# Gate/up of two dense layers as 2x2 block products, with stationary tokens and three loads moved

## The chip, the core and the metric

The kernel runs on one core of a Trainium2 chip. The metric is the device time of one execution in microseconds (us). Engines are named as the profile names them: PE multiplies matrices (PEld is its loading of stationary operands), DVE is the vector engine, ACT the activation engine, POOL the general one, and SP issues nearly all DMAs, in its program's order.

## What is computed

Two transformer blocks run one after the other on 256 tokens of width 1024, in f32. Each has two layers, so four in all, numbered L = 0 to 3. A layer is a modulation vector (a product of one or two condition vectors with a 1024 x 6144 matrix), a token mixer, and a feed-forward part. The feed-forward part of layers 0, 2 and 3 is a dense SwiGLU of hidden width 2816; in layer 1 it is a mixture of eight experts. Layers 2 and 3 use the 256 tokens, and layer 2 another 256 context tokens beside them.

```python
def swiglu(h, w_gate, w_up, w_down):
    return (jax.nn.silu(h @ w_gate) * (h @ w_up)) @ w_down

mod = cond @ ada_w[l] + ada_b[l]            # 6 x 1024 numbers a layer
x = x + gate_m * (mixed @ w_out[l])
h = rms_norm(x, ffn_norm_g[l]) * (1.0 + scale_f) + shift_f
x = x + gate_f * swiglu(h, ffn_w_gate, ffn_w_up, ffn_w_down)
```

## The kernel before

**Gate/up.** `ffn(L, T)` stands once for each engine; T is the number of 128-token tiles (2 in layers 0 and 3, 4 in layer 2). Gate and up weights come in 11 loads of 2 MB, each 256 gate and 256 up columns for all 1024 inputs (8 chunks k of 128). In layers 0 and 3 the first two loads, the cover, are taken with the tokens stationary, since not all tokens are ready yet (L1600). The other nine go through L1674 as plain products: 128 weight columns are stationary, the 256 tokens move past, 8 chunks of k, for gate and up and for two column halves. That is 32 products of 128x128 by 128x256 a load; each f32 product is two MATMUL instructions in the trace. ACT applies silu (L2343), DVE multiplies gate and up (L3166) into `ffT`, and the down product (L1753, in layer 3 L1715) reads `ffT`.

**Layer 2** does its 20 column steps as 2x2 block products already: `pair_products` on PE (L1633), `pair_silu` on ACT, `pair_sums` and `weight_sums` on DVE. Tokens and k are halved, DVE makes sums of token blocks and of weight blocks, PE makes seven products of 4 chunks in place of eight, and DVE puts the results together with additions. The sums of step p+1 (`weight_sums`) are in DVE's program in the middle of step p, and one of them overwrites a weight block in the ring. Layer 3's down product has the same form (`hidden_pair`, `down_weights`).

**Modulation loads.** In layer 0's feed-forward part the modulations of layers 1 and 2 are computed beside it. A modulation load (M, n) is 2 MB, named by the layer M that it serves. DVE multiplies it by the condition (`vector_mods`, L2533 and L2537) and adds it to a sum; a load for layer 1 takes four instructions over 1024 columns, one for layer 2 eight. When DVE is through it gives the ring slot back (semaphore `freed`). After every fourth load PE adds up the partitions (`mods_sum`, L994), and waits for that load's slot to be given back first. `GU_MODS` and `DOWN_MODS` list which loads ride with which gate/up and down load. Four half loads of 1 MB, for a late gate of layer 0, are multiplied by PE (`half_load`, L1022).

**The ring.** In layers 0 and 1 all loads share five ring slots of 2 MB (`sb_weights0` to `sb_weights4`) in turn. SP goes through one list: gate/up load, its modulation loads, a half load where there is one, next gate/up load. Before each load it waits for the slot's last user (`claim`); nothing behind it in the list is issued meanwhile. A gate/up load's slot is given back by PE after its last product, a modulation load's by DVE. In layer 3 four slots are in use and no modulation loads.

**End of the experts.** The results of the last experts are fetched back by ACT's DMAs into one buffer, `y_back`, in four turns (`bring_back`), and DVE adds them to x (`add_back`, L3290) between rounds of the last expert.

## Time and profile before

| | |
|---|---|
| time, median of 3 | 2699.82 us (2698.61 to 2701.79) |
| the profiled execution | 2701.39 us, span 2698.7 us, mean granted clock 0.992 |
| PE busy | 2626.2 us, 97% of the span |
| DVE, ACT, POOL busy | 1027.1, 449.6, 43.8 us |
| layer 0 gate/up, nine plain loads | 173.75 to 310.04 us |
| layer 0 down | 311.48 to 392.15 us |
| layer 3 gate/up, nine plain loads | 2496.08 to 2624.7 us |

Times of rows are in us from the start of the span. A row of a timeline is a run of instructions of one line: start, time to its end, engine, line, operation, tile written <- tiles read, shapes, count, and in brackets the idle time ahead of it with the line that ended it. SPq rows are SP's DMA issues.

### The profile page before, as it was taken

How to read it: one execution, taken by the hardware profiler on the slowest of the kernel's cores; microseconds unless marked ns; L12 is line 12 of the kernel's file. 1: busy time of each engine (PE TensorE's matmuls, PEld its weight loads, DVE VectorE, ACT ScalarE, POOL GpSimd, SP SyncE). 2: the span in 40 equal slices, each digit the busy share in tenths (PEclk: the TensorE clock that was granted, in tenths of full speed). 3: DMA queues.
4: the chain of work that ended last, by engine and by line, in shares of the span. 5: the costliest groups of instructions: out<-in, count | busy, mean ns of one | idle time of the engine just before them, and what ended most of it. 6: DMA issues, size and time to landing. Idle time of an engine off the chain costs nothing.

```text
span 2698.7 us, 42182 instructions
## 1 busy us (share of the span) xinstructions
PE 2626.2 (97%) x18832; PEld 1433.4 (53%) x18832; DVE 1027.1 (38%) x2083; ACT 449.6 (17%) x963; POOL 43.8 (2%) x74
## 2 busy tenths in 40 slices
PE   7999999999999999999999998999999999989998
PEld 4568647433433434334334445558886445554883
DVE  3533457211110110210124768646675422273034
ACT  1110011200000100000013434321110023332000
POOL 0000000001001001000000000000000000000000
PEclk9999999999999999999999999999999999999999
DMA  8979865699999999999972440024253341113541
GB/s 315 326 255 328 321 218 187 230 389 404 414 410 409 409 405 411 402 409 406 407 305 94 181 145 21 33 94 156 104 176 149 126 159 63 66 61 117 163 149 71
DMA packets 230885, 639.98 MB, mean 237 GB/s; under 512 B 14980, under 2 KB 97160, under 8 KB 205032
## 3 DMA queue, kind: packets, MB, share of 16 engines
q1 hardware_dynamic: 227624, 628.92, 61.7%
q0 software_dynamic: 2496, 6.19, 0.6%
q8 instruction: 150, 2.46, 0.4%
q10 hardware_dynamic: 576, 2.10, 0.2%
q14 instruction: 39, 0.32, 0.0%
HBM read 632.31 MB, written 6.95 MB: 237 GB/s over the span
## 4 chain that ended last, share of the span: by engine, by line
PE 91%; DVE 4%; DMA 2%; SPq 2%; ACT 1%; issue 1%; DVEq 0%; ACTq 0%
PE banks L1867 21%; PE banks L1886 11%; PE banks L1674 9%; PE banks L1633 9%; PE banks L1753 8%; PE banks L1336 6%; PE banks L1394 6%; PE banks L1233 3%; PE banks L1600 3%; PE banks L1715 2%; PE banks L1193 2%; PE banks L966 1%; DMA sb_weights<-ada_w 1%; SPq L717 1%; PE banks L1102 1%; DVE sb_gate_bc L2915 1%
## 5 line engine op out<-in xcount | busy, mean ns | idle before, releaser
L1867 PE MATMUL banks<-sb_weights,sb_arena 128*32 128x512 f32 (+1 forms) x3840 | 364.3, 539 | 0.2 <-ACT sb_arena L2393 0.2
L1867 PEld LDWEIGHTS banks<-sb_weights,sb_arena 128*32 128x32 f32 x3840 | 129.3, 110 | 231.1 <-issue 210.8
L1674 PE MATMUL banks<-sb_hT,sb_weights 128*128 128x256 f32 x1152 | 251.2, 380 | 0.4 <-ACT sb_arena L2312 0.4
L1674 PEld LDWEIGHTS banks<-sb_hT,sb_weights 128*128 128x128 f32 x1152 | 218.3, 190 | 33.1 <-issue 2.9
L3365 DVE TENSOR_TENSOR sb_hT<-sb_hT,banks 128x256 f32<-128x256 f32 (+1 forms) x96 | 53.6, 558 | 472.2 <-ACT sb_hT L2419 410.9
L1753 PE MATMUL banks<-sb_weights,sb_arena 128*128 128x512 f32 x528 | 229.4, 594 | 1.5 <-ACT sb_gate_bc L2028 1.5
L1867 PE MATMUL banks<-sb_arena 128*32 128x512 f32 (+1 forms) x2304 | 219.8, 539 | 0.0
L1886 PE MATMUL banks<-sb_weights,sb_hT 128*32 128x512 f32 (+1 forms) x2240 | 184.2, 488 | 4.3 <-DVE sb_hT L3365 4.3
L1753 PEld LDWEIGHTS banks<-sb_weights,sb_arena 128*128 128x128 f32 x528 | 99.5, 190 | 125.8 <-issue 123.9
L1336 PE MATMUL banks<-sb_weights,sb_hT 128*128 128x512 f32 (+1 forms) x400 | 162.4, 563 | 1.4 <-ACT sb_mod_rows L2143 1.4
L2419 ACT ACTIVATE sb_hT<-banks 128x256 f32<-128x256 f32 (+1 forms) x96 | 34.3, 357 | 772.6 <-PE banks L1867 770.6
L1394 PE MATMUL banks<-sb_hT,sb_weights 128*128 128x512 f32 (+1 forms) x384 | 154.9, 557 | 0.0
L1867 PEld LDWEIGHTS banks<-sb_arena 128*32 128x32 f32 x2304 | 77.6, 110 | 137.6 <-issue 126.1
L2537 DVE SCALAR_TENSOR_TENSOR sb_mixT<-sb_weights,sb_cond,sb_mixT 128x1024 f32<-128x1024 f32 x112 | 136.8, 1278 | 25.0 <-DMA sb_weights<-w_mod 24.5
L1886 PEld LDWEIGHTS banks<-sb_weights,sb_hT 128*32 128x32 f32 x2240 | 75.4, 111 | 111.0 <-issue 83.8
L2537 DVE SCALAR_TENSOR_TENSOR sb_arena<-sb_weights,sb_cond,sb_arena 128x1024 f32<-128x1024 f32 x98 | 122.3, 1278 | 3.5 <-DMA sb_weights<-w_mod 3.3
L1336 PEld LDWEIGHTS banks<-sb_weights,sb_hT 128*128 128x128 f32 x400 | 75.5, 192 | 79.1 <-issue 77.5
L1633 PE MATMUL banks<-sb_hT,sb_weights 128*128 128x256 f32 x480 | 113.6, 379 | 0.0
L1394 PEld LDWEIGHTS banks<-sb_hT,sb_weights 128*128 128x128 f32 x384 | 72.0, 190 | 72.9 <-issue 69.8
L1886 PE MATMUL banks<-sb_arena,sb_hT 128*32 128x512 f32 (+1 forms) x1344 | 110.0, 486 | 0.0
L3395 DVE TENSOR_TENSOR sb_arena<-banks,sb_gate_bc 128x512 f32<-128x512 f32 x8 | 5.5, 691 | 262.1 <-PE banks L1886 262.1
L1633 PEld LDWEIGHTS banks<-sb_hT,sb_weights 128*128 128x128 f32 x480 | 91.0, 190 | 14.4 <-issue 2.3
(374 smaller groups left out, 2791.3 us busy)
## 6 DMA issues: line engine op xcount, KB each, us to landing
sb_weights<-moe_w_gate SPq DMA_DIRECT2D x70, 1024.0 KB, 15.0
sb_weights<-moe_w_up SPq DMA_DIRECT2D x70, 1024.0 KB, 18.8
sb_weights<-moe_w_down SPq DMA_DIRECT2D x70, 1024.0 KB, 17.5
sb_weights<-w_mod SPq DMA_DIRECT2D x48, 1024.0 KB, 6.9
sb_weights<-w_ffn_in SPq DMA_DIRECT2D x44, 1024.0 KB, 7.7
sb_arena<-moe_w_gate SPq DMA_DIRECT2D x42, 1024.0 KB, 15.2
sb_arena<-moe_w_up SPq DMA_DIRECT2D x42, 1024.0 KB, 19.8
sb_arena<-moe_w_down SPq DMA_DIRECT2D x42, 1024.0 KB, 18.2
```

The costliest lines, as they stand in the source:

```text
L1193: mm = pe.matmul(psum[:, out_bank(L, n, t), :], mixT[:, k, t * P:(t + 1) * P], ring[w[n]][:, k, :], start=(k == 0), stop=(k == 4))
L1233: mm = pe.matmul(psum[:, out_bank(L, n, t), :], mixT[:, k, t * P:(t + 1) * P], ring[j[n]][:, k, :], start=(k == first), stop=(k == last))
L1336: mm = pe.matmul(dst[:, cols], hT[:, k, t * P:(t + 1) * P], ring[j][:, k, cols], start=(k == 0), stop=(k == KC - 1))
L1394: mm = pe.matmul(dst, ring[j][:, k, h * P:(h + 1) * P], hT[:, k, 0:w], start=(k == 0), stop=(k == KC - 1))
L1600: mm = pe.matmul(psum[:, n, :], hT[:, k, t * P:(t + 1) * P], ring[js[b]][:, k, :], start=(k == 0), stop=(k == KC - 1))
L1633: mm = pe.matmul(psum[:, bank, half], weights[k], tokens[k], start=(start and k == 0), stop=(k == 3), skip_group_check=not start)
L1674: mm = pe.matmul(dst, ring[j][:, k, lo:lo + P], hT[:, k, 0:T * P], start=(k == 0), stop=(k == KC - 1))
L1715: return pe.matmul(psum[:, PAIR_BANK[m], :], a, w, start=first, stop=last)
L1753: mm = pe.matmul(psum[:, bank, :], ffT[:, 8 * kb + k, t * P:(t + 1) * P], ring[j][:, k, :], start=(kb == 0 and k == 0), stop=(kb == 2 and ...
L1867: mm = pe.matmul(psum[32 * q:32 * q + 32, expert_bank(u, g), 0:2 * w], ex_hT[:, half * GROUPS + g, k, :], wts[:, q, :, :, :], start=(k == ...
L1886: return pe.matmul(psum[32 * q:32 * q + 32, bank, 0:at.stop - at.start], ex_ff[:, lo:lo + GROUP], slot_k1024[j][:, k % 4, at], start=(k == ...
L2537: ins = STT(acc, w, by, acc, ALU.mult, ALU.add)
```

## The change

1. The nine loads of layers 0 and 3 become nine steps of the block form that layer 2 has, 256 columns each (`PAIR_STEPS = {0: 9, 2: 20, 3: 9}`). Tokens are stationary now (128 x 128) and 256 weight columns move, so a step is seven products of 4 chunks, 28 in place of 32. The hidden values come out by token; PE turns them back with four transposes a step (`turn_hidden`), one step later, and ACT copies them to `ffT` (`copy_hidden`).
2. DVE makes four weight sums a step (`weight_sums`), each over 4x256 columns, and six additions and multiplications of 256 columns (`pair_sums`).
3. Layer 0's modulation loads (1, 9), (1, 10) and (1, 11) go to the down stage, and two places of gate/up stay empty. In DVE's program the loads now stand behind `pair_sums(p)` of a step. The late half loads are taken a little later within a step.
4. Layer 3: the down stage's sums are spread anew (`hidden_pair`, `down_weights`), with a new buffer for the first.
5. `y_back` has two buffers, and the four fetches come in two pairs. `final_norm_g` is loaded in layer 1.

The core of the diff:

```diff
-GU_MODS = {0: [[], [(1, 0), (1, 1)], [(1, 2)], [(1, 3)], [(1, 4)], [(1, 5)], [(1, 6)], [(1, 7)],
-               [(1, 8)], [(1, 9)], [(1, 10), (1, 11)]],
+GU_MODS = {0: [[], [(1, 0), (1, 1)], [(1, 2)], [(1, 3)], [], [(1, 4)], [(1, 5)], [(1, 6)], [(1, 7)], [], [(1, 8)]],
...
-DOWN_MODS = {0: [[(2, n)] for n in range(4)], 2: [[(3, n)] for n in range(7, 12)]}
+DOWN_MODS = {0: [[(1, 9), (1, 10)], [(1, 11), (2, 0)], [(2, 1)], [(2, 2), (2, 3)]], 2: [[(3, n)] for n in range(7, 12)]}
...
-PAIRS = 20
+PAIR_STEPS = {0: 9, 2: 20, 3: 9}
+PAIRS = sum(PAIR_STEPS.values())
...
-        y_back = view(15360, D)
+        y_back = [view(15360, D), view(14080, D)]
...
+                def turn_hidden(p):
+
+                    pe.wait_ge(hb_done, hidden + 4 + p + 1)
+                    if p:
+                        pe.wait_ge(cover_copied, c.up(cover_copied))
+                    for h in range(2):
+                        for t in range(TX):
+                            tr = transpose(psum[:, 6, (TX * h + t) * P:(TX * h + t + 1) * P], pair_hb[:, t, h * P:(h + 1) * P])
+                    tr.then_inc(cover_turned, 1)
...
+                            still, moving = (weights[k], tokens[k]) if T == 4 else (tokens[k], weights[k])
...
+                    elif T == 2:
+                        turn_hidden(p - 1)
+                    pe.wait_ge(pair_copied, added + 2 * p + 1)
...
+                def copy_hidden(p):
+
+                    act.wait_ge(cover_turned, c.up(cover_turned))
+                    at = 2 * (p + 2) * T * P
+                    act.activation(arena[:, at:at + 512], psum[:, 6, :], ACT.Copy).then_inc(cover_copied, 1)
...
+                    j, use = gu_at[L, cover_loads(T) + (p // 2 if T == 4 else p)]
+                    if T == 2 or p % 2 == 0:
                         dve.wait_ge(landed_of(L)[j], 32 * use)
...
+                elif L in PAIR_STEPS:
+                    if L == 0:
+                        vector_mods(1, slice(0, 1))
+                    for p in range(PAIR_STEPS[L]):
+                        pair_sums(p)
+                        for n in range(HALF if L == 3 and p < PAIR_STEPS[L] - 1 else 0):
+                            if (HALF + n) // 2 - 2 == p - 1:
+                                hidden_pair(n)
+                        if L == 0:
...
+                            vector_mods(p + 1, slice(1, None) if p == 0 else slice(None))
...
-                        if last and r in (2, 4, 6, 8):
-                            bring_back(r // 2 - 1)
+                        if last and r in (2, 5):
+                            for n in range(2):
+                                bring_back(2 * (r // 3) + n)
```

What this does to the order of instructions is seen at three places of layer 0's gate/up stage. The loads after the cover are called load 2 to load 10 here, and step p uses load p+2.

On DVE, before, from the end of modulation load (1, 0) in slot 3 on: the gate/up product (L3166) and the four instructions of each modulation load.

```order
L2537 SCALAR_TENSOR_TENSOR sb_mixT<-sb_weights3,sb_cond,sb_mixT 128x1024 [waits sums_linked] x2
L3166 TENSOR_TENSOR sb_arena<-sb_arena,banks 128x256 [waits silu_done]
L2537 SCALAR_TENSOR_TENSOR sb_mixT<-sb_weights4,sb_cond,sb_mixT 128x1024 [waits freed3,landed4]
L2537 SCALAR_TENSOR_TENSOR sb_mixT<-sb_weights4,sb_cond,sb_mixT 128x1024
L2537 SCALAR_TENSOR_TENSOR sb_mixT<-sb_weights4,sb_cond,sb_mixT 128x1024 [waits sums_linked] x2
L3166 TENSOR_TENSOR sb_arena<-sb_arena,banks 128x256 [waits silu_done]
L2537 SCALAR_TENSOR_TENSOR sb_mixT<-sb_weights1,sb_cond,sb_mixT 128x1024 [waits freed4,landed1]
L2537 SCALAR_TENSOR_TENSOR sb_mixT<-sb_weights1,sb_cond,sb_mixT 128x1024
L2537 SCALAR_TENSOR_TENSOR sb_mixT<-sb_weights1,sb_cond,sb_mixT 128x1024 [waits sums_linked] x2
L3166 TENSOR_TENSOR sb_arena<-sb_arena,banks 128x256 [waits silu_done] x2
```

The same place after, from the end of (1, 0) on; L3095 to L3100 are the weight sums, L3123 to L3144 the additions of a step, L2612 the modulation loads (1, 1) and (1, 2).

```order
L2612 SCALAR_TENSOR_TENSOR sb_mixT<-sb_weights3,sb_cond,sb_mixT 128x1024 [waits sums_linked] x2
L3123 TENSOR_TENSOR sb_gate_bc<-sb_gate_bc,banks 128x256 [waits pair_copied]
L3095 TENSOR_TENSOR sb_xn<-sb_weights3 128x1024 [waits landed3]
L3096 TENSOR_TENSOR sb_weights3<-sb_weights3 128x4x256
L3098 TENSOR_TENSOR sb_xn<-sb_xn,sb_weights3 128x1024 [waits weight_sums_made]
L3100 TENSOR_TENSOR sb_hT<-sb_weights3,sb_xn 128x4x256 [waits weight_sums_made]
L3129 TENSOR_TENSOR sb_gate_bc<-sb_gate_bc,banks 128x256 [waits silu_done]
L3136 TENSOR_TENSOR sb_gate_bc<-sb_gate_bc,banks 128x256 [waits pair_added,dve_link,gu_done]
L3137 TENSOR_TENSOR sb_gate_bc<-sb_gate_bc 128x256
L3138 TENSOR_TENSOR sb_gate_bc<-sb_gate_bc,banks 128x256
L3142 TENSOR_TENSOR sb_arena<-sb_gate_bc 128x256 [waits dve_link]
L3144 TENSOR_TENSOR sb_arena<-sb_gate_bc 128x256 [waits silu_done]
```

```order
L2612 SCALAR_TENSOR_TENSOR sb_mixT<-sb_weights4,sb_cond,sb_mixT 128x1024 [waits freed3,landed4]
L2612 SCALAR_TENSOR_TENSOR sb_mixT<-sb_weights4,sb_cond,sb_mixT 128x1024
L2612 SCALAR_TENSOR_TENSOR sb_mixT<-sb_weights4,sb_cond,sb_mixT 128x1024 [waits sums_linked] x2
L3123 TENSOR_TENSOR sb_gate_bc<-sb_gate_bc,banks 128x256 [waits pair_copied]
L3095 TENSOR_TENSOR sb_mixT<-sb_weights0 128x1024 [waits landed0]
L3096 TENSOR_TENSOR sb_weights0<-sb_weights0 128x4x256
L3098 TENSOR_TENSOR sb_mixT<-sb_mixT,sb_weights0 128x1024 [waits weight_sums_made]
L3100 TENSOR_TENSOR sb_hT<-sb_weights0,sb_mixT 128x4x256 [waits weight_sums_made]
```

The modulation load in slot 4 stood behind one product, with no wait for a landing but its own; now it stands behind a whole step, whose weight sums wait for load 3 in slot 3, and the next step's for load 4 in slot 0.

On SP, before, from load 3 on (half loads are 128x1024, modulation loads 128x2048).

```order
L770 DMA sb_weights3<-ffn_w_gate 128x8x256 [waits freed3]
L771 DMA sb_weights3<-ffn_w_up 128x8x256
L752 DMA sb_weights4<-ada_w 128x2048 [waits freed4]
L752 DMA sb_weights4<-ada_w 128x2048
L770 DMA sb_weights0<-ffn_w_gate 128x8x256 [waits freed0]
L771 DMA sb_weights0<-ffn_w_up 128x8x256
L752 DMA sb_weights1<-ada_w 128x2048 [waits freed1]
L752 DMA sb_weights1<-ada_w 128x2048
L761 DMA sb_weights2<-ada_w 128x1024 [waits freed2]
```

And after, from the same load on.

```order
L796 DMA sb_weights3<-ffn_w_gate 128x8x256 [waits freed3]
L797 DMA sb_weights3<-ffn_w_up 128x8x256
L778 DMA sb_weights4<-ada_w 128x2048 [waits freed4]
L778 DMA sb_weights4<-ada_w 128x2048
L796 DMA sb_weights0<-ffn_w_gate 128x8x256 [waits freed0]
L797 DMA sb_weights0<-ffn_w_up 128x8x256
L787 DMA sb_weights1<-ada_w 128x1024 [waits freed1]
L787 DMA sb_weights1<-ada_w 128x1024
L796 DMA sb_weights2<-ffn_w_gate 128x8x256 [waits freed2]
L797 DMA sb_weights2<-ffn_w_up 128x8x256
```

In both, load 4 (slot 0) is behind a modulation load that waits for slot 4. Load 5 was behind one that waits for slot 1 and a half load; it is now behind the half load, which takes slot 1.

On PE, before: the end of load 4, the sum over the partitions (L994), the half load.

```order
L1674 MATMUL banks<-sb_hT,sb_weights0 128x256 [waits hb_done]
L1674 MATMUL banks<-sb_hT,sb_weights0 128x256 x15
L994 MATMUL banks<-sb_mixT,sb_sum_sel 32x512 [waits freed4]
L994 MATMUL banks<-sb_mixT,sb_sum_sel 32x512 x3
L1022 MATMUL banks<-sb_weights2,sb_cond 32x256 [waits landed2]
L1022 MATMUL banks<-sb_weights2,sb_cond 32x256 x7
L1674 MATMUL banks<-sb_hT,sb_weights3 128x256 [waits hb_done,landed3]
```

And after: the end of step 2 (load 4), the sum (L1021), the half load (L1049) and the start of step 3.

```order
L1674 MATMUL banks<-sb_hT 128x256 [waits pair_added]
L1674 MATMUL banks<-sb_hT 128x256 x3
L1674 MATMUL banks<-sb_weights0,sb_arena 128x256 x4
L1021 MATMUL banks<-sb_mixT,sb_sum_sel 32x512 [waits freed4]
L1021 MATMUL banks<-sb_mixT,sb_sum_sel 32x512 x3
L1049 MATMUL banks<-sb_weights1,sb_cond 32x256 [waits landed1]
L1049 MATMUL banks<-sb_weights1,sb_cond 32x256 x7
L1674 MATMUL banks<-sb_weights2,sb_hT 128x256 [waits hb_done,landed2]
```

The sum still waits for slot 4, that is for (1, 3); DVE's program now has (1, 3) behind the additions of step 2, whose last product is the one just ahead of the sum.

## Rows read from the trace of the kernel before

**Rows 1.** The page, part 4: shares of the chain that ended last.
```profile
PE 91%; DVE 4%; DMA 2%; SPq 2%; ACT 1%; issue 1%; DVEq 0%; ACTq 0%
```

**Rows 2.** Timeline of PE, layer 0's gate/up stage.
```profile
173.75 7.07 PE L1674 MATMUL banks<-sb_hT,sb_weights 128*128 128x256 f32 x32
180.66 1.04 PE L966 MATMUL banks<-sb_ident,sb_arena 128*128 128x128 f32 x8
181.53 7.07 PE L1674 MATMUL banks<-sb_hT,sb_weights 128*128 128x256 f32 x32
...
189.99 27.89 PE L1674 MATMUL banks<-sb_hT,sb_weights 128*128 128x256 f32 x128 [0.39 <-ACT sb_arena L2312]
217.81 1.07 PE L994 MATMUL banks<-sb_mixT,sb_sum_sel 128*32 128x512 f32 x8
```

**Rows 3.** Timeline of PE, layer 0's down stage.
```profile
311.48 14.00 PE L1753 MATMUL banks<-sb_weights,sb_arena 128*128 128x512 f32 x32 [1.45 <-ACT sb_gate_bc L2028]
...
379.00 1.92 PE L994 MATMUL banks<-sb_mixT,sb_sum_sel 128*32 128x512 f32 x16
...
392.15 3.60 PE L1057 MATMUL banks<-sb_ones 128*128 128x512 f32 x8
```

**Rows 4.** Timeline of DVE, layer 0's gate/up and down stages.
```profile
167.50 0.42 DVE L3061 TENSOR_TENSOR sb_arena<-sb_arena,banks 128x256 f32<-128x256 f32 x1 [6.44 <-ACT sb_arena L2306]
...
174.70 1.41 DVE L2533 TENSOR_SCALAR sb_mixT<-sb_weights,sb_cond 128x1024 f32<-128x1024 f32 x2
176.03 2.47 DVE L2537 SCALAR_TENSOR_TENSOR sb_mixT<-sb_weights,sb_cond,sb_mixT 128x1024 f32<-128x1024 f32 x2
...
181.61 4.86 DVE L2537 SCALAR_TENSOR_TENSOR sb_mixT<-sb_weights,sb_cond,sb_mixT 128x1024 f32<-128x1024 f32 x4
...
326.64 2.74 DVE L2533 TENSOR_SCALAR sb_mixT<-sb_weights,sb_cond 128x1024 f32<-128x1024 f32 x4 [5.99 <-PE banks L994]
329.30 34.14 DVE L2537 SCALAR_TENSOR_TENSOR sb_mixT<-sb_weights,sb_cond,sb_mixT 128x1024 f32<-128x1024 f32 x28
```

**Rows 5.** Timeline of SP's issues, loads 3 and 4.
```profile
178.53 0.38 SPq L770 DMA_DIRECT2D sb_weights<-ffn_w_gate  x1
178.95 0.58 SPq L771 DMA_DIRECT2D sb_weights<-ffn_w_up  x1
186.50 1.27 SPq L752 DMA_DIRECT2D sb_weights<-ada_w  x2
...
189.60 1.04 SPq L771 DMA_DIRECT2D sb_weights<-ffn_w_up  x1
```

**Rows 6.** Weight tiles, SP's issues of load 3: from issue to landing.
```profile
DMA to landing us min/median/max: 5.5/6.7/8.0
```

**Rows 7.** Weight tiles, SP's issues of load 4: from issue to landing.
```profile
DMA to landing us min/median/max: 8.3/9.6/10.8
```

**Rows 8.** Timeline of PE, step 1 of layer 2's block products.
```profile
1814.04 1.89 PE L1633 MATMUL banks<-sb_hT,sb_weights 128*128 128x256 f32 x8
...
1826.13 1.88 PE L1064 MATMUL banks<-sb_arena,sb_ones 128*128 128x512 f32 x4
```

**Rows 9.** Timeline of DVE, end of layer 2's step 0.
```profile
1814.24 0.42 DVE L3050 TENSOR_TENSOR sb_arena<-sb_arena,banks 128x256 f32<-128x256 f32 x1 [1.95 <-PE banks L1633]
...
1815.71 0.42 DVE L3055 TENSOR_TENSOR sb_arena<-sb_arena 128x256 f32<-128x256 f32 x1
```

**Rows 10.** Timeline of DVE, layer 3, first and last of four weight sums.
```profile
2599.03 1.22 DVE L3105 TENSOR_TENSOR sb_mixT<-sb_weights 128x1024 f32<-128x1024 f32 x1
...
2602.55 1.23 DVE L3110 TENSOR_TENSOR sb_mixT<-sb_mixT,sb_weights 128x1024 f32<-128x1024 f32 x1
```

**Rows 11.** Timeline of PE, layer 3's gate/up stage.
```profile
2514.14 110.67 PE L1674 MATMUL banks<-sb_hT,sb_weights 128*128 128x256 f32 x512
```

**Rows 12.** Timeline of PE, last expert of layer 1.
```profile
1360.39 17.01 PE L1886 MATMUL banks<-sb_weights,sb_hT 128*32 128x512 f32 x192 [4.25 <-DVE sb_hT L3365]
```

**Rows 13.** Windows: stretch and length, busy time by engine, granted clock, DMA share, GB/s.
```profile
33.20:36.90 3.70, 0.02 (x1) 0.01 (x1) 3.12 (x12) 3.07 (x9) 0.00 (x0) 0.79 1.06 385
36.90:42.20 5.30, 5.27 (x13) 4.23 (x14) 0.00 (x0) 1.12 (x1) 0.00 (x0) 0.50 1.08 364
```

More of the change, by code:

```diff
@@ L573, in sum_bank @@
         def sum_bank(L, i):
[L575 removed]
+            return 6 if L == 2 else 4 if i < 11 else 0
         def mods_of_mixer(L):
@@ L1622, in turn_cover @@
                     tr.then_inc(cover_turned, 1)
+                def turn_hidden(p):
[6 more added lines that the diff above has]
+                    tr.then_inc(cover_turned, 1)
                 def pair_products(p, j, cc):
-                    gate, up = ([ring[j][:, k, h * GU + cc * P:h * GU + (cc + 1) * P] for k in range(KC)] for h in range(2))
+                    w = P if T == 4 else GU
+                    gate, up = ([ring[j][:, k, h * GU + cc * w:h * GU + (cc + 1) * w] for k in range(KC)] for h in range(2))
                     lo, hi = slice(0, 2 * P), slice(2 * P, 4 * P)
+                    first, second = slice(0, T * P // 2), slice(T * P // 2, T * P)
                     near, far = 2 * (p % 2), 2 * (p % 2) + 1
+                    added, summed_tiles = 2 * steps_before(L), 4 * paired_before(L)
                     def product(bank, half, weights, tokens, start=False):
                         for k in range(4):
-                            mm = pe.matmul(psum[:, bank, half], weights[k], tokens[k], start=(start and k == 0), stop=(k == 3),
+                            still, moving = (weights[k], tokens[k]) if T == 4 else (tokens[k], weights[k])
+                            mm = pe.matmul(psum[:, bank, half], still, moving, start=(start and k == 0), stop=(k == 3),
                                            skip_group_check=not start)
@@ L1639, in pair_products @@
                     tokens = lambda k0, at: [hT[:, k0 + k, at] for k in range(4)]
-                    summed = lambda n: [tok_sums[n][:, k, :] for k in range(4)]
-                    mixed = lambda n: [weight_sum(p, n)[:, k, :] for k in range(4)]
-                    product(near, lo, gate[0:4], tokens(0, lo), True).then_inc(gu_done, 1)
-                    pe.wait_ge(weight_sums_made, 4 * (p + 1))
+                    summed = lambda n: [tok_sums_of[L][n][:, k, :] for k in range(4)]
+                    mixed = lambda n: [weight_sum(L, p, n)[:, k, :] for k in range(4)]
+                    product(near, lo, gate[0:4], tokens(0, first), True).then_inc(gu_done, 1)
+                    pe.wait_ge(weight_sums_made, 4 * (steps_before(L) + p + 1))
                     if p == 0:
-                        pe.wait_ge(tok_sums_made, 4)
+                        pe.wait_ge(tok_sums_made, summed_tiles + 4)
                     tag(product(far, lo, mixed(0), summed(1), True))
@@ L1670, in ffn @@
                             continue
-                        for half, dst in enumerate(ff_banks(u, T)):
+                        if L in PAIR_STEPS:
+                            pair_products(n, j, 0)
+                        for half, dst in enumerate(() if L in PAIR_STEPS else ff_banks(u, T)):
                             lo = half * GU + cc * P
@@ L2340, in ffn @@
                             pair_silu(p)
-                    for u in (2 * b, 2 * b + 1) if b >= loads and T < 4 else ():
+                    elif L in PAIR_STEPS and b >= loads:
+                        pair_silu(b - loads)
+                    for u in (2 * b, 2 * b + 1) if b >= loads and L not in PAIR_STEPS else ():
                         act.wait_ge(gu_done, c.up(gu_done))
                         act.activation(sg[:, u % 2, :], ff_banks(u, T)[0], ACT.Silu).then_inc(silu_done, 1)
-                    if b == loads and T < 4:
+                    if b == loads and L not in PAIR_STEPS:
                         copy_cover()
@@ L3052, in pair_sums @@
                     link(TT(q, q, far[:, hi], ALU.add))
-                    TT(ffT[:, 2 + p, lo], first, q, ALU.mult)
+                    hidden = (ffT[:, 2 + p, lo], ffT[:, 2 + p, hi]) if T == 4 else (pair_hb[:, 0, :], pair_hb[:, 1, :])
+                    if T == 2 and p:
+                        dve.wait_ge(cover_turned, turned_before(L) + 1 + p)
+                    TT(hidden[0], first, q, ALU.mult)
                     dve.wait_ge(silu_done, c.up(silu_done))
-                    TT(ffT[:, 2 + p, hi], second, cross, ALU.mult).then_inc(hb_done, 1)
+                    TT(hidden[1], second, cross, ALU.mult).then_inc(hb_done, 1)
                 for n in range(4):
@@ L3178, in ffn @@
                     dve.wait_ge(gate_ready, c.up(gate_ready))
-                    for s in range(1, 6):
+                    for n in (7, 8):
+                        hidden_pair(n)
+                    down_weights(1)
+                    for n in (9, 10):
+                        hidden_pair(n)
+                    for s in range(2, 6):
                         down_weights(s)
@@ L3375, in expert @@
                             send_rows()
-                        if last and r in (3, 5, 7, 9):
-                            add_back((r - 3) // 2)
+                        if last and r in (5, 8):
+                            for n in range(2):
+                                add_back(2 * (r // 3 - 1) + n)
                         if r == 3 and (scatters or last):
```

164 lines of the change are left out of this document (107 added, 57 removed).

## The prediction, made blind

> **What bounds the kernel now.** I read the chain of waits first: 91% of the span is PE [rows 1], so what is taken off PE counts wherever PE is never kept waiting. Then PE's timeline of layer 0's gate/up stage: plain loads stand one behind the other, 13.95 us each (27.89 us for two), with sums of 1 us between [rows 2]. DVE is half idle there, and a modulation load takes it 4.86 us of each 14 [rows 4]. Last I read SP's issues, since five ring slots serve two kinds of load: SP issues a modulation load at 186.50, the moment DVE gives slot 4 back (181.61 + 4.86) [rows 4, 5]. That link, from DVE's progress to the next landing, is harmless now because DVE is early.
>
> **What the products save.** A step has 28 products in place of 32 of the same size. Layer 2's step, the same seven groups of four, takes 12.09 us from one start to the next [rows 8], so 1.73 us a group. Eight transposes take 0.87 us (180.66 to 181.53) [rows 2], so the four new ones 0.44. A step is 12.5 us. In layer 3 a plain load takes 13.83 us (110.67 us for 512 instructions, 64 a load) [rows 11]: 1.3 us less each, 11.7 for nine, less 0.4 for the last transposes behind the stage: **-11.3 us**. Its cover is DVE's time: four weight sums 4.75 us (2599.03 to 2602.55 + 1.23) [rows 10], the close of a step (additions and products) 1.9 us (1814.24 to 1815.71 + 0.42) [rows 9] and two more operations of 0.42, so 7.5 us, and two sums of hidden blocks under 2.5 us; that fits into 12.5. No modulation load rides there, and a slot is given back two steps before DVE asks for its next user, so the loads are there. If that cover failed, each step would cost the landing wait that layer 0 has below.
>
> In layer 0 the same would be nine times 1.4 us, 12.8 us. I don't count on it, for the reason of the next part.
>
> **Where layer 0's loads go.** DVE works in its program's order. (1, 1) now stands behind the whole of step 0, and SP's next entries are a modulation load that needs (1, 1)'s slot and, behind it, load 4. So load 4 can't be issued before DVE has closed step 0 and worked through (1, 1); but the weight sums of step 2, which DVE reaches right after, need load 4. DVE then waits for a landing that it has itself only just let go, and what it owes the step, the hidden values and the next modulation load, stands behind that wait. The circle repeats.
>
> Its prices: a gate/up load alone lands 8.4 us after its first issue (178.53 to 178.95 + 8.0) [rows 5, 6]. A modulation load issued first and the gate/up load queued behind it land 13.9 us after (186.50 to 189.60 + 10.8) [rows 5, 7]. No row has a half load ahead of a gate/up load; it lies between 8.4 and 13.9, and at half the bytes of the modulation load I take the middle, 11.1. After the landing DVE needs 4.75 (weight sums), 2.3 (close, 1.9 and 0.4) and 4.86 (modulation load): 11.9 us.
>
> The ledger, on the clock of the trace. DVE's third cover product still ends at 167.9 [rows 4]; three token sums, a fourth, the weight sums of step 0 and the fourth cover product follow (some 7.7 us), then (1, 0) as now in 3.8 us (174.70 to 176.03 + 2.47): 179.4.
> - Load 3 alone: 179.4 + 8.4 + 11.9 = 199.7, (1, 1) done. PE ends step 0 near 187.
> - Modulation load and load 4: 199.7 + 13.9 + 11.9 = 225.5, (1, 2) done. PE gets load 4 at 213.6, and had ended step 1 near 204.
> - Half load and load 5: 225.5 + 11.1 + 11.9 = 248.5, (1, 3) done. PE stands behind step 2 since about 231, since its sum waits for (1, 3).
> - Now PE leads: sum 1, half load 1, three groups of step 3, 5.2: 255.7; copy and addition 0.8: 256.5; load 6 (in (1, 3)'s slot) landed at 256.9; PE ends step 3 at 263.1. Step 4's first groups to 268.3; load 7, issued at 263.5, lands at 271.9; weight sums, close and (1, 4): 283.8.
> - Modulation load and load 8: +25.8: 309.6. Modulation load, half load and load 9: 13.9 + 2.7 + 11.9 = 28.5: 338.1. Load 10 alone, with 1.6 us for the late gate's columns: 8.4 + 11.9 + 1.6 = 21.9: 360.0, (1, 7) done, for which PE's second sum waits.
> - PE: sum 1, step 8 12.5, then transposes, spread and gate copy, about 4: the down stage starts near **377.5 instead of 311.48: +66 us**.
>
> **The down stage.** (2, 0) uses the same sums as (1, 11), so DVE can begin it only after PE's sum of (1, 8) to (1, 11). That sum stood behind the first down load; now it is behind the third. First three loads 14.0, 14.0 and 10.5 (six of eight chunks) [rows 3], the last transposes 0.4, sum 1: 39.9 us. Then the four loads of (2, n) on DVE, 36.8 us (326.64 to 329.30 + 34.14) [rows 4]: 76.7. PE's last sum, 1.9 us, waits for that, and the last down load with a small turn follows, 11.3 us (379.00 + 1.9 to 392.15) [rows 3]: 89.9 against 80.7 now (311.48 to 392.15), **+9 us**. The three moved loads (4.86 us each) ahead of it cost nothing of their own: DVE has them done before the third load ends.
>
> **PE's clock.** In this trace, after 3.7 us in which PE did next to nothing, the granted clock of its first 5.3 us of work was 0.50, the 1.2 GHz level; that is 2.6 us lost [rows 13]. Most of the new waits are followed by work that DVE's 11.9 us hide. PE sets the pace behind the two sums: two times 2.6, **+5 us**; from 0 to some 30, if all that PE has on the path between 248.5 and 268.3 and after 360.0 (some 28 us) ran at half. The Trainium skill ("TensorE: Matmul & The Clock Gate", section "HAM oscillation — how this bites in real kernels") says that bursts of matmuls parted by waits for a DMA each start at the lower clock. By it every step of this stage would begin at half, which the second rival prices from rows; [rows 13] agrees for one wait.
>
> **The rest.** The two buffers of `y_back` let a fetch land before DVE asks for it. PE's 4.25 us ahead of the last expert's down products [rows 12] go: **-4.3 us**; if the second pair is late, 0. SP's load of `final_norm_g` moves beside other work. ACT gets a copy of 512 columns a step and is mostly idle. Layers 1 and 2 don't change, and later loads start from slots that layer 0 gives back, so a delay of layer 0 goes through to the end.
>
> **The sum.** +66 + 9 + 5 - 4.3 - 11.3 = +64.4 us. The profiled execution took 2701.39 us, 1.6 above the median of 2699.82; the difference is applied to the median: 2764, rounded to **2765 us**.
>
> **Rivals.**
> 1. *The loads are there when DVE asks* (the other side, not slower). It decides at one point: load p+3 landed when DVE begins its weight sums in step p, which needs the slot ahead of it in SP's list free some 14 us earlier. For it: the stage's bytes shrink, and DVE's sum a step, 12.7 us, just about fits PE's 12.5. Against it: the slot is DVE's to give, and comes after the additions that close a step. Price if all hides: 2699.8 - 12.8 - 11.3 - 4.3 = 2671. With the two sums still waiting (7.2 us each, close and modulation load) and the down stage 9 longer: about 2695, which counts as no change.
> 2. *PE cold throughout the stage.* Every step starts after a wait and runs at 1.2 GHz: 25 us a step. Then the steps in which PE leads cost twice (+28 in place of +5), and the others, at 25.8 a round, begin to touch the rim: 2788 to 2800. For it: [rows 13]. Against it: between the waits PE works for 12 us and more on end, and the same row's next stretch is at full clock.
> 3. *Landings cheaper or dearer.* Eight landings are in the ledger; if each is 1.5 us off, since the queue is emptier or another load is on it: 12 us either way, 2753 to 2777. Same mechanism as the forecast.
>
> **How the numbers follow.** The forecast with its spread of landings has 0.84, rival 2 0.09, rival 1 0.07 (0.03 all hidden, 0.04 with sums and down stage). The range takes the landings' 12 us and the clock's term from 0 up to about half of rival 2's: 2745 to 2790; it leaves out most of both rivals and a little of the forecast. A measurement of this kernel can tell about 0.2%, 5.4 us, from no change: faster 0.04, same 0.03, slower 0.93.
>
> **What would show it.** Right: in layer 0's gate/up stage PE waits some 18 us twice, ahead of the sums of (1, 3) and (1, 7), and some 5 to 12 us ahead of steps 2, 6 and 7's loads; DVE's longest waits there are for landings, right at the first weight sum, 10 us and more; the down stage starts near 377 and takes 90 us; layer 3's stage is 11 us shorter with DVE never late; the 4.25 us before the last expert's down products are gone. Wrong: weight sums in layer 0 that start without a wait, or loads issued before the modulation load ahead of them is done.

## The result, and the profile after

The changed kernel takes 2763.64 us (median of 4, 2762.63 to 2764.88) against 2700.16 for the kernel before in the same runs: ratio 1.0235, 95% interval 1.0217 to 1.0253. That is 63.5 us slower; forecast were 2765 and 64.4. The profiled execution took 2762.76 us with a span of 2760.9.

The stages, each from the start of one to the start of the next on PE (us):

| stretch | before | after | difference |
|---|---|---|---|
| layer 0, gate/up: first block product to first down product | 137.73 | 208.52 | +70.8 |
| layer 0, down: to the gap fillers (L1057, L1084) | 80.67 | 89.96 | +9.3 |
| layer 0's end to the end of layer 1's experts | 1001.95 | 996.72 | -5.2 |
| to layer 3's gate/up stage | 1101.98 | 1101.69 | -0.3 |
| layer 3, gate/up | 128.57 | 115.20 | -13.4 |
| layer 3, down, to the end of the span | 74.05 | 74.69 | +0.6 |

With 0.4 us ahead of layer 0's stage these make the 62.2 us between the spans.

First the shares of the chain that ended last, from the page of the changed kernel (part 4; [rows 1] is the same line before), and then PE's waits between 160 and 480 us (what waited, what it waited for; us in all, times, longest):

```profile
PE 81%; DVE 4%; ACT 1%; issue 1%; DMA 0%; SPq 0%; DVEq 0%; ACTq 0%
```

```profile
PE banks L1021 <- DVE sb_mixT L2612: 38.9, 2, 21.0
PE banks L1674 <- DMA sb_weights<-ffn_w_up: 19.5, 3, 7.9
PE banks L1049 <- DMA sb_weights<-ada_w: 6.0, 1, 6.0
PE banks L1812 <- DMA sb_weights<-ffn_w_down: 5.6, 1, 5.6
PE banks L1674 <- DVE sb_hT L3100: 5.5, 4, 2.2
```

The shares of the changed kernel add up to 87% only: its chain is followed back to 354.9 us of the span and no further, so this line can't be set against [rows 1], and the fall from 91% to 81% is no measure of what PE lost. The five rows are one. PE stands 75.5 us: the two sums of modulation loads (L1021) wait 38.9 us for DVE, three gate/up loads and a half load 25.5 us for landings, a down load 5.6 us, and the weight sums (L3100) cost 5.5. In the kernel before, PE's waits in layer 0's gate/up stage came to 0.4 us. Who is late for whom shows on DVE. One round of it, start, length, instruction, and in brackets the idle time before and what ended it:

```profile
194.81 4.87 DVE L2612 SCALAR_TENSOR_TENSOR sb_mixT<-sb_weights,sb_cond,sb_mixT 128x1024 f32<-128x1024 f32 x4
199.60 0.41 DVE L3123 TENSOR_TENSOR sb_gate_bc<-sb_gate_bc,banks 128x256 f32<-128x256 f32 x1
212.96 1.23 DVE L3095 TENSOR_TENSOR sb_mixT<-sb_weights 128x1024 f32<-128x1024 f32 x1 [12.95 <-DMA sb_weights<-ffn_w_up]
...
219.94 4.87 DVE L2612 SCALAR_TENSOR_TENSOR sb_mixT<-sb_weights,sb_cond,sb_mixT 128x1024 f32<-128x1024 f32 x4
```

and SP's issues in the same moments:

```profile
199.71 0.82 SPq L778 DMA_DIRECT2D sb_weights<-ada_w  x2
200.57 0.43 SPq L796 DMA_DIRECT2D sb_weights<-ffn_w_gate  x1
201.05 2.55 SPq L797 DMA_DIRECT2D sb_weights<-ffn_w_up  x1
```

DVE finishes (1, 1) at 199.68 and gives its slot back. SP issues (1, 3) at 199.71 and only then load 4, for which PE had given a slot back with the end of step 0, near 187. DVE has one addition to do (199.60) and then stands 12.95 us, until that load has landed at 212.96. Then come 7 us of step work and 4.87 of (1, 2), which ends at 224.81: the next round. This is the circle of the prediction, row by row.

PE in layer 0's two stages:

```profile
212.98 3.72 PE L1674 MATMUL banks<-sb_weights,sb_hT 128*128 128x256 f32 x8 [7.61 <-DMA sb_weights<-ffn_w_up]
...
249.90 1.93 PE L1021 MATMUL banks<-sb_mixT,sb_sum_sel 128*32 128x512 f32 x8 [20.99 <-DVE sb_mixT L2612]
...
363.61 1.94 PE L1021 MATMUL banks<-sb_mixT,sb_sum_sel 128*32 128x512 f32 x8 [17.89 <-DVE sb_mixT L2612]
...
382.64 14.00 PE L1812 MATMUL banks<-sb_weights,sb_arena 128*128 128x512 f32 x32 [1.18 <-ACT sb_gate_bc L2089]
...
442.50 17.02 PE L1812 MATMUL banks<-sb_weights,sb_arena 128*128 128x512 f32 x32 [5.56 <-DMA sb_weights<-ffn_w_down]
459.45 1.92 PE L1021 MATMUL banks<-sb_mixT,sb_sum_sel 128*32 128x512 f32 x16
...
472.60 3.60 PE L1084 MATMUL banks<-sb_ones 128*128 128x512 f32 x8
```

These answer to [rows 2] and [rows 3]: the down stage starts at 382.64 instead of 311.48 and ends at 472.60 instead of 392.15.

Layer 3's stage (answers to [rows 11]): the start of the first and second step, the spread of the gate between them, and the first down product; then, from the kernel before, the same spread:

```profile
2571.01 1.89 PE L1674 MATMUL banks<-sb_weights,sb_hT 128*128 128x256 f32 x8
...
2584.29 1.88 PE L1091 MATMUL banks<-sb_arena,sb_ones 128*128 128x512 f32 x4
2586.01 1.89 PE L1674 MATMUL banks<-sb_weights,sb_hT 128*128 128x256 f32 x8
...
2686.21 6.17 PE L1765 MATMUL banks<-sb_weights,sb_arena 128*128 128x512 f32 x14
```

```profile
2512.32 1.99 PE L1064 MATMUL banks<-sb_arena,sb_ones 128*128 128x512 f32 x4 [1.39 <-ACT sb_arena L2312]
```

Eight steps take 100.2 us (2586.01 to 2686.21), 12.53 each, against 110.67 for eight plain loads. DVE is never late. The 1.39 us that PE waited ahead of the spread are gone as well.

The last expert of layer 1 (answers to [rows 12]):

```profile
1431.81 20.82 PE L1947 MATMUL banks<-sb_weights,sb_hT 128*32 128x512 f32 x256
1452.45 15.66 PE L1947 MATMUL banks<-sb_arena,sb_hT 128*32 128x512 f32 x192
```

The down products now run through without the wait of 4.25 us.

### The profile page after: what moved, and what is told of

Same layout as the page of the kernel before. It is cut to its first block, busy times and chain, and to the rows that moved or that the text cites. A ratio compares the mean times of both kernels' runs of the same rounds, so it can differ in the third digit from the quotient of the medians.

```text
span 2760.9 us, 42334 instructions
## 1 busy us (share of the span) xinstructions
PE 2620.0 (95%) x18760; PEld 1420.8 (51%) x18760; DVE 1146.5 (42%) x2253; ACT 475.1 (17%) x1017; POOL 43.8 (2%) x74
## 4 chain that ended last, share of the span: by engine, by line
PE 81%; DVE 4%; ACT 1%; issue 1%; DMA 0%; SPq 0%; DVEq 0%; ACTq 0%
PE banks L1928 21%; PE banks L1674 13%; PE banks L1947 10%; PE banks L1812 8%; PE banks L1363 6%; PE banks L1421 5%; PE banks L1260 3%; PE banks L1765 2%; PE banks L1627 2%; PE banks L993 1%; DVE sb_gate_bc L2990 1%; PE banks L1220 1%; PE banks L1144 1%; PE banks L1129 1%; PE banks L1344 1%
## 5 line engine op out<-in xcount | busy, mean ns | idle before, releaser
L2612 DVE SCALAR_TENSOR_TENSOR sb_mixT<-sb_weights,sb_cond,sb_mixT 128x1024 f32<-128x1024 f32 x112 | 136.8, 1279 | 26.3 <-DMA sb_weights<-w_mod 23.6
L1674 PE MATMUL banks<-sb_weights,sb_hT 128*128 128x256 f32 x432 | 108.8, 397 | 19.5 <-DMA sb_weights<-ffn_w_up 19.5
L2612 DVE SCALAR_TENSOR_TENSOR sb_arena<-sb_weights,sb_cond,sb_arena 128x1024 f32<-128x1024 f32 x98 | 122.4, 1279 | 2.9 <-DMA sb_weights<-w_mod 2.6
L1363 PEld LDWEIGHTS banks<-sb_weights,sb_hT 128*128 128x128 f32 x400 | 75.5, 191 | 79.1 <-issue 77.5
L1674 PE MATMUL banks<-sb_hT,sb_weights 128*128 128x256 f32 x480 | 113.6, 379 | 0.0
L1421 PEld LDWEIGHTS banks<-sb_hT,sb_weights 128*128 128x128 f32 x384 | 72.0, 190 | 72.9 <-issue 69.8
L1674 PEld LDWEIGHTS banks<-sb_weights,sb_hT 128*128 128x128 f32 x432 | 85.5, 200 | 37.9 <-DMA sb_weights<-ffn_w_up 21.2
L1674 PEld LDWEIGHTS banks<-sb_hT,sb_weights 128*128 128x128 f32 x480 | 91.0, 190 | 14.4 <-issue 2.3
```

What stands on the lines that cost most here:

```text
L1363: mm = pe.matmul(dst[:, cols], hT[:, k, t * P:(t + 1) * P], ring[j][:, k, cols], start=(k == 0), stop=(k == KC - 1))
L1421: mm = pe.matmul(dst, ring[j][:, k, h * P:(h + 1) * P], hT[:, k, 0:w], start=(k == 0), stop=(k == KC - 1))
L1674: mm = pe.matmul(psum[:, bank, half], still, moving, start=(start and k == 0), stop=(k == 3), skip_group_check=not start)
L2612: ins = STT(acc, w, by, acc, ALU.mult, ALU.add)
```

## The experiments

**The theory**: layer 0 loses by an order, not by work. A gate/up load stands in SP's list behind a modulation load whose slot DVE gives back only right before DVE asks for that gate/up load. **The rivals**: landings too slow for the shorter steps whatever the order; DVE too full (12.7 us of work in a step of 12.5, as the prediction has it); the block products slow with layer 0's tiles.

### DVE's modulation load ahead of the weight sums

```diff
                     TT(cross, cross, far[:, hi], ALU.add).then_inc(pair_added, 1)
+                    if L == 0:
+                        vector_mods(p + 1, slice(1, None) if p == 0 else slice(None))
                     if p + 1 < PAIR_STEPS[L]:
                         weight_sums(p + 1)
...
-                            vector_mods(p + 1, slice(1, None) if p == 0 else slice(None))
```

> The changed kernel with one move: in each of layer 0's steps DVE does the step's modulation load ahead of the next weight sums, not at the end. Instructions, bytes and SP's list stay. My theory (a circle of orders: DVE waits for a landing that it has only just let go): after giving a modulation load's slot back DVE now has 4.75 (weight sums), 2.3 (close) and, after the next cross term, 4.86 (next modulation load) before it asks for the load that is queued behind, some 12.3 us against a landing of 13.9, so a wait of about 2 us in a round is left, most of it beside PE's 12.5. The gate/up stage takes about 132 us in place of 208.5, and the kernel 2763.6 - 76 = 2688; the down stage still takes 90. Rival 1 (the landings are too slow for the shorter steps whatever the order, or the block products with this layer's tiles are slow): the waits for gate/up landings stay at 10 us and more and the time above 2745. Rival 2 (DVE is too full: 12.7 us of work a step and a modulation load now in the way of the weight sums): PE waits 4 us and more a step for weight sums, 2710 to 2725.

Measured: 2690.14 us, ratio 0.9964 (0.995 to 0.9978) to the kernel before. The down stage starts at 310.51 instead of 382.64. Same instructions, same bytes, same list on SP. DVE in this kernel, two rounds:

```profile
197.52 4.87 DVE L2612 SCALAR_TENSOR_TENSOR sb_mixT<-sb_weights,sb_cond,sb_mixT 128x1024 f32<-128x1024 f32 x4
202.30 1.22 DVE L3095 TENSOR_TENSOR sb_mixT<-sb_weights 128x1024 f32<-128x1024 f32 x1
...
211.62 4.87 DVE L2612 SCALAR_TENSOR_TENSOR sb_mixT<-sb_weights,sb_cond,sb_mixT 128x1024 f32<-128x1024 f32 x4
216.40 1.21 DVE L3095 TENSOR_TENSOR sb_xn<-sb_weights 128x1024 f32<-128x1024 f32 x1
```

The weight sums follow the modulation load without a wait. DVE gives a slot back at 202.39 and asks for the gate/up load queued behind it at 216.40: 14.0 us, in which the load lands. Rival 1 is out: the landings are much as they were (the second half of load 4 lands 11.4 us after its issue, in the changed kernel 11.9), and DVE hardly sees them. Two waits of DVE for gate/up loads are left in the stage, 5.2 us together. Rival 3 falls as well: where PE doesn't wait, a group of layer 0's products follows the last by 1.72 us (200.46 to 202.18), as in layer 2's steps [rows 8].

### The next gate/up load ahead of the modulation load, on SP

```diff
-                    mods(with_gu[b])
+                    if L:
+                        mods(with_gu[b])
+                    elif b:
+                        mods(with_gu[b - 1])
```

(and PE skips the slots in the same order.) DVE's order is that of the changed kernel.

> The changed kernel with DVE's order as it is, but SP's list moved: in layer 0's gate/up stage each modulation load stands one place later, behind the next gate/up load. The same circle, broken from its other side: the gate/up load that DVE asks for no longer stands behind an entry that needs DVE's slot. My theory: most waits of DVE for gate/up loads go; some stay where a half load or a slot of the ring holds SP up. About 60 of the 71 us come back: 2763.6 - 63 = 2700, range 2690 to 2715; the down stage still takes 90. Rival (landings too slow, or products slow): above 2745.

Measured: 2703.42 us, ratio 1.001 (1.0001 to 1.002); 60 of the lost 63.5 us come back from the other side of the circle (56.8 of them at the down stage's start, 325.83 in place of 382.64), though 3 less than I had put. PE in this kernel (its lines stand five to seven further down):

```profile
226.11 1.93 PE L1026 MATMUL banks<-sb_mixT,sb_sum_sel 128*32 128x512 f32 x8 [7.85 <-DVE sb_mixT L2619]
...
305.19 1.93 PE L1026 MATMUL banks<-sb_mixT,sb_sum_sel 128*32 128x512 f32 x8 [8.99 <-DVE sb_mixT L2619]
...
325.83 14.00 PE L1819 MATMUL banks<-sb_weights,sb_arena 128*128 128x512 f32 x32 [1.18 <-ACT sb_gate_bc L2096]
```

The two sums still wait, since (1, 3) and (1, 7) still come after the whole step on DVE: the first rival of the prediction has these two waits at 7.2 us each, and they measured 7.85 and 8.99.

### DVE's work taken away, the order left

```diff
+                few = 8 if L == 0 and M == 1 and n < 8 and n % 4 else 1024
-                at = slice(1024 * h, 1024 * (h + 1))
+                at = slice(1024 * h, 1024 * h + few)
```

> The changed kernel, DVE's order and SP's list as they are, but of layer 0's modulation loads (1, 1), (1, 2), (1, 3), (1, 5), (1, 6) and (1, 7) DVE multiplies only 8 of each 1024 columns (some 0.3 us in place of 4.86); the loads still come whole. Layer 1's modulation values are not computed with that, so its routing differs and nothing after layer 0 is compared. It tells whether DVE's work or the circle of orders holds layer 0 up. Circle: every round still has the landing wait of 13.3 us and the 7 us of weight sums and close, and only 4.6 us of each of six rounds goes: (1, 3) done at 236 in place of 249.85, and layer 0's down stage starts at about 355 in place of 382.64 (-27). Rival (DVE is too full, 12.7 us a step against PE's 12.5): without this work DVE is early, PE never waits, and the down stage starts at 300 to 310. The first weight sums of a step still wait 10 us and more for a landing by the one, and don't by the other.

Run once, 2731.89 us; only layer 0 is read from it. The down stage starts at 354.82 (forecast 355):

```profile
354.82 14.00 PE L1812 MATMUL banks<-sb_weights,sb_arena 128*128 128x512 f32 x32 [1.18 <-ACT sb_gate_bc L2089]
```

and on DVE, in the round shown above for the changed kernel:

```profile
193.37 0.63 DVE L2613 SCALAR_TENSOR_TENSOR sb_mixT<-sb_weights,sb_cond,sb_mixT 128x8 f32<-128x8 f32 x4
...
207.17 1.23 DVE L3096 TENSOR_TENSOR sb_mixT<-sb_weights 128x1024 f32<-128x1024 f32 x1 [11.37 <-DMA sb_weights<-ffn_w_up]
```

With 4.24 us less to do in a round (4.87 less 0.63) DVE still waits 11.37 us (12.95 with the work) for a load that SP let go when the tiny modulation load was done. Taking most of six modulation loads' work away gives 28 us back at the down stage's start; moving the work, all of it kept, gave 72. Rival 2, a DVE too full, is out as the cause of the 71 us.

### The three moved loads behind one down load

```diff
-DOWN_MODS = {0: [[(1, 9), (1, 10)], [(1, 11), (2, 0)], [(2, 1)], [(2, 2), (2, 3)]],
+DOWN_MODS = {0: [[(1, 9), (1, 10), (1, 11)], [(2, 0)], [(2, 1)], [(2, 2), (2, 3)]],
```

on top of DVE's new order.

> The same, and the three moved modulation loads all ride behind layer 0's first down load, (2, 0) alone behind the second. My theory of the down stage: its 9 us are the wait of (2, 0) for PE's sum of (1, 8) to (1, 11), which stands behind the third down load; now it stands behind the second, and the stage takes about 81 us: 2688 - 9 = 2679, some 3 us below layer 3's part alone. Rival: DVE's seven modulation loads in that stage fill it whatever the order (14.6 + 36.8 us and the sums): the stage stays near 90 and the kernel at 2688.

Measured: 2679.24 us, ratio 0.9922 (0.9906 to 0.9939), 10.9 us below the run without it. PE and DVE in the down stage of this kernel:

```profile
338.85 1.07 PE L1021 MATMUL banks<-sb_mixT,sb_sum_sel 128*32 128x512 f32 x8
...
391.85 3.60 PE L1084 MATMUL banks<-sb_ones 128*128 128x512 f32 x8
```

```profile
340.08 2.74 DVE L2608 TENSOR_SCALAR sb_mixT<-sb_weights,sb_cond 128x1024 f32<-128x1024 f32 x4 [12.56 <-PE banks L1021]
```

The sum stands behind the second down load (28.1 us after the stage's start at 310.74, not 38.4), (2, 0) starts with it, and the stage takes 81.1 us: 8.6 less than in the run without the move (89.7), and 0.4 more than before, which is the last turn of four transposes. Most of the rest, 1.9 us, lies in layer 1's routing (last section).

### Layer 3 alone

```diff
-PAIR_STEPS = {0: 9, 2: 20, 3: 9}
+PAIR_STEPS = {2: 20, 3: 9}
```

with the tables and banks of the kernel before for layer 0.

> Layer 0 as in the kernel before: plain loads, the modulation loads where they were, its late gate in the bank it had; layer 3's block products and the two buffers of y_back stay. Theory: nothing outside layer 0 depends on layer 0's form. In the changed kernel the lag behind the kernel before is 80.5 us at the end of layer 0's down stage (472.60 against 392.15) and 62.2 at the end of the span, so the rest of the change is worth -18.2: 2700.1 - 18.2 = 2682. Rival: part of the 18.2 us is slack that the late layer 0 left behind (loads of later layers with more time to land); then 2685 to 2692, with waits in layers 1 to 3 that the changed kernel doesn't have.

Measured: 2681.74 us, ratio 0.9932 (0.9916 to 0.9949), where the theory had 2682. Some 1.7 us of the gain are layer 1's routing, which is shorter in this profile than in the kernel before (16.45 us against 18.13, last section). So the parts add up to within 2 us, and no more than that can lie in slack that layer 0's late end had left. Layer 3's stage takes 115.20 us here too. A first build of it took layer 0's late gate from a bank that held something else; its tokens were routed otherwise and the program went through its second pass over the experts (4682.81 us), so nothing is read from it.

Next to 2679.24 this prices layer 0's block products once the circle is open. The gate/up stage takes 138.72 us here (174.18 to 312.90; the first half load stands behind the copy of the cover in this build and waits 1.39 us for it, 1.0 more than in the kernel before), 137.73 in the kernel at 2679.24 (173.01 to 310.74) and 137.73 in the kernel before. So they bring nothing yet: most of their 12.8 us is eaten by four waits for weight sums (7.6 us) and the half clock behind two of them (3.4). The two longer waits (2.23 and 2.79) come behind the two landings that DVE still waits for; the two of 1.31 us don't: there the modulation load itself stands ahead of the weight sums on DVE.

### One buffer of y_back

The kernel at 2679.24 with `y_back` as it was before the change, one buffer and one fetch at a time.

> The kernel with DVE's modulation loads first and three of them behind the first down load (2679.2), with y_back back to one buffer and one fetch at a time. Theory: the PE wait ahead of the last expert's down products returns and the products behind it start at the lower clock: the 192 instructions behind it took 17.01 us in the kernel before and 15.67 in the changed one. 4.25 + 1.3 = 5.6 us: 2685. Rival: only the 4.25 us, or less, since the end of the stage has other limits: 2680 to 2683.

Measured: 2686.69 us (2682.49 to 2688.43), 7.4 us more.

```profile
1358.11 17.32 PE L1947 MATMUL banks<-sb_weights,sb_hT 128*32 128x512 f32 x192 [3.60 <-DVE sb_hT L3474]
```

The wait is back, and the 192 products behind it take 17.32 us. From the start of these down products (1349.17) to the next stage (1390.73) it is 41.56 us, against 36.13 with two buffers (1349.15 to 1385.28): 5.4 us belong to the buffer, as expected with the clock's part in; the rest lies elsewhere, 1.7 of it in the routing.

### Spread otherwise over the loads

```diff
-GU_MODS = {0: [[], [(1, 0), (1, 1)], [(1, 2)], [(1, 3)], [], [(1, 4)], [(1, 5)], [(1, 6)], [(1, 7)], [], [(1, 8)]],
+GU_MODS = {0: [[], [(1, 0), (1, 1)], [], [(1, 2)], [(1, 3)], [(1, 4)], [], [(1, 5)], [(1, 6)], [(1, 7)], [(1, 8)]],
```

on top of the kernel at 2679.24.

> The kernel with DVE's modulation loads first and three of them behind the first down load (2679.2), and the table of modulation loads spread otherwise over the gate/up loads: (1, 2) and (1, 3) behind loads 3 and 4, (1, 4) behind 5, (1, 5) to (1, 8) behind loads 7 to 10. In the kernel at 2679.2, layer 0's PE still has four waits for weight sums, 7.6 us, two of them with 1.8 us more of half clock behind. Theory: load 3 now takes the slot that PE gives back at about 175 and lands before DVE asks for it, and two of the later waits go in the same way, since fewer modulation loads stand just ahead of a gate/up load that DVE needs; one wait of 1.3 to 2.8 us may stay. 2679.2 - 7 to -10: about 2671. Rival: the waits only move to other steps, since DVE's 12.7 us a step hardly fit into PE's 12.5: 2676 to 2682.

Measured: 2672.32 us. In this build the sum that now falls behind the last gate/up load overwrote the bank of layer 0's gate, so layer 1 saw other values; the next one gives that sum a bank of its own (`4 if i < 10 else 2 if i == 10 else 0`).

> The kernel with the respread table of modulation loads (DVE's modulation loads ahead of the weight sums, three of them behind the first down load), with the one sum that now falls behind the last gate/up load in a bank of its own, so that layer 0's gate columns are whole. The order on every engine is that of the run at 2672.3, so the time should be too: 2672, PE with at most one wait of about 1 us in layer 0's gate/up stage. Layer 1's routing is the reference's now, which can move its part by 2 us either way. Rival: the earlier time belonged to the other routing: 2677 to 2682.

Measured: 2672.03 us (2669.48 to 2674.57), ratio 0.9889 (0.9872 to 0.9905) to the kernel before: the fastest of these kernels. PE's waits in this kernel from 165 to 395 us, and its first down product:

```profile
PE banks L1812 <- ACT sb_gate_bc L2089: 1.7, 1, 1.7
PE banks L993 <- DVE sb_xn L2669: 1.7, 2, 1.0
PE banks L1144 <- ACT sb_hT L2132: 0.9, 1, 0.9
PE banks L1674 <- DVE sb_hT L3100: 0.9, 1, 0.9
```

```profile
300.81 7.13 PE L1812 MATMUL banks<-sb_weights,sb_arena 128*128 128x512 f32 x16 [1.69 <-ACT sb_gate_bc L2089]
```

One wait of 0.9 us for weight sums is left, and the gate/up stage takes 127.6 us (from 173.26), 10.2 less than before: now layer 0's block products pay. The time falls by 7.2 us only; in the two profiles layer 1's routing is 3.6 us longer here (last section). So DVE's work does fit into a step.

## Why the prediction was right, point by point

**Layer 0's gate/up stage.** The ledger against the rows, when DVE has done each modulation load:

| | (1, 1) | (1, 2) | (1, 3) | (1, 4) | (1, 5) | (1, 6) | (1, 7) | down stage |
|---|---|---|---|---|---|---|---|---|
| forecast | 199.7 | 225.5 | 248.5 | 283.8 | 309.6 | 338.1 | 360.0 | 377.5 |
| measured | 199.68 | 224.81 | 249.85 | 288.25 | 313.41 | 341.27 | 363.55 | 382.64 |

Up to (1, 3) it holds within 1.4 us. The half load with a gate/up load behind it, which no row of before showed, took 13.2 us from the first issue to DVE's start (224.83 to 238.00) and not the 11.1 of the middle: it sits near the upper end. The one step that came out wrong by more is the passage after the first sum. Load 7 was put down as issued at 263.5 and landed at 271.9; it went at 267.89 and landed at 277.47, 5.6 us late. Of these 1.4 were there at (1, 3); 1.9 are PE's way through the sum, the half load and step 3, partly at the lower clock (it came to the end of step 3 at 266.37, not 263.1); 1.1 lie between that end and the issue, and 1.2 in the landing, 9.6 us in place of 8.4. The clock is a term of its own in the prediction: +66 and +5 were forecast, 71.2 measured at the down stage's start. The clock took 3.6 of its 5 (next paragraph), and the late landings made up the rest; that the two meet within 0.2 us is luck.

**DVE's work in a step.** The prediction's 12.7 us is a slip: its own terms, 7.5 and 4.86, add up to 12.4, and the rows show 12.2 to 12.3 (212.96 to 224.81, and the addition of 0.41). The ledger doesn't use the figure, but the rival of a DVE too full looked stronger by it than it was.

**The clock.** Windows of the changed kernel (stretch and length, busy time by engine, granted clock, DMA share, GB/s):

```profile
212.98:216.70 3.72, 3.72 (x8) 2.52 (x8) 3.69 (x4) 0.00 (x0) 0.00 (x0) 0.53 0.00 0
...
249.90:253.50 3.60, 3.60 (x25) 1.00 (x25) 0.00 (x0) 0.60 (x1) 0.00 (x0) 0.50 0.66 194
253.50:263.00 9.50, 9.50 (x49) 8.35 (x46) 3.36 (x4) 1.36 (x3) 0.00 (x0) 0.97 1.06 393
...
363.60:367.00 3.40, 3.39 (x12) 1.52 (x13) 0.00 (x0) 0.60 (x1) 0.00 (x0) 0.55 0.67 180
367.00:376.00 9.00, 9.00 (x45) 7.92 (x45) 0.57 (x2) 1.75 (x4) 0.00 (x0) 1.00 1.04 418
```

Behind these waits PE runs 3 to 4 us at 1.2 GHz and is at 2.4 GHz after that; behind the 5.56 us wait in the down stage it stays at 0.50 from 442.50 to 448.00. Behind the two sums the lower clock costs 2.1 us (1.8, and 0.3 in the next stretch) and 1.5 us, 3.6 in all, where 2.6 each were put; the other starts at half, as at 212.98, are hidden behind DVE. The second rival (cold throughout, 2788 to 2800) falls by the rows at 253.50 and 367.00. The Trainium skill ("TensorE: Matmul & The Clock Gate", section "HAM oscillation — how this bites in real kernels") says that each burst behind a wait for a DMA starts at the lower clock; the trace agrees for the starts, and the bursts here are long enough for that to be a small part. The 3.7 us of [rows 13], which the prediction set beside that page, ended with an instruction of ACT and not with a DMA.

**The down stage.** +9 forecast, +9.3 measured, and (2, 0) does wait for the sum behind the third down load, 20.87 us on DVE. One link was not as told: PE doesn't wait at its last sum. It waits 5.56 us at 442.50 for a down load that stood in SP's list behind (2, 3), runs some 3 us longer at the lower clock, and comes to the sum at 459.45, 0.4 after DVE (424.93 + 34.14 = 459.07). So in this link the 89.9 is luck: two ways that the prediction didn't set side by side end 0.4 us apart. That the sum's place sets the stage is shown by the run that moved it (81.1 us).

**Layer 3.** -11.3 forecast; -13.4 in the stage and +0.6 behind it, -12.7, measured. The products are as costed (1.31 us a load; 1.3 forecast). Mis-sized was what lies between the first load and the second: the plain form spread the gate right after the cover's transposes and waited 1.39 us for ACT's copy; in the block form the transposes stand within the step, and the copy is long done.

**The last expert.** -4.3 forecast, -5.2 measured for the whole stretch. The wait's 4.25 us are only a part: the products behind it took 17.01 us in [rows 12] for the 192 that take 15.66 now, 1.35 us of lower clock. The row showed it, and I read its bracket alone. From the start of these products to the next stage it is 41.92 us before and 36.12 after, 5.8 less.

**The prediction's rival 1**, the loads there in time, gave 2671 if all hides. It is not what happens in the changed kernel, but with its two tables and one order altered the time is 2672. The condition wasn't met, and the price came out right only in sum: for 12.8, 11.3 and 4.3 us the runs show 10.2 (layer 0's stage), 12.7 (layer 3) and 5.4 (the buffer).

Both misses, layer 3's 1.4 us and the last expert's 0.9, gain, and they are why 64.4 became 62.2 between the spans.

## What to carry to other kernels

Before a faster step is put where loads share a ring, write down for each load which entry stands ahead of it in the issuing queue, who frees that entry's slot, and what that engine waits for next: if it is the very load, every step pays a whole landing, as here 13 us in a round. The cure is an order (free the slot a step's work earlier, or issue the needed load first); here neither added an instruction or a byte. And a wait of PE can cost more than its length: ahead of the last expert's down products 4.25 us of wait came with 1.35 us of lower clock.
